# A hybrid decoder layer: SiLU as one ScalarE function, chained opening loads, gate and up side by side, a later plan of side slabs, a halved last block

## The chip, the cores and the metric

One Trainium2 chip; the kernel runs on 8 of its cores at once, each with its own TensorE (matmul), VectorE, ScalarE, GpSimd and SyncE. The cores do not speak to each other. The time is the device time of the slowest core, in microseconds.

## What is computed

One layer for 8 prompts of 2048 tokens and 128 samples of 8 tokens, model width 1024, FFN width 2816. Each core has one prompt and 16 samples.

```python
def swiglu(x, w_gate, w_up, w_down):
    return (jax.nn.silu(x @ w_gate) * (x @ w_up)) @ w_down

def layer_forward(x, conv_buf, lru_h, pool_buf, mem_k, mem_v, pos0, p):
    x = x + 0.5 * swiglu(rmsnorm(x, p['ffn1_norm']), p['ffn1_w_gate'], p['ffn1_w_up'], p['ffn1_w_down'])
    h = rmsnorm(x, p['mix_norm'])
    proj = h @ p['w_in']
    u_lru, gate, u_pool = jnp.split(proj, [LRU_WIDTH, 2 * LRU_WIDTH], axis=-1)
    u_conv, conv_buf = causal_conv(u_lru, conv_buf, p['conv_w'], p['conv_b'])
    hs, lru_h = rglru(u_conv, lru_h, p['lru_wa'], p['lru_ba'], p['lru_wx'], p['lru_bx'], p['lru_lambda'])
    y_lru = jax.nn.gelu(gate) * hs
    y_pool, pool_buf = pool_mixer(u_pool, pool_buf, pos0, p['pool_w'], p['pool_scale'])
    x = x + jnp.concatenate([y_lru, y_pool], axis=-1) @ p['w_out']
    x = x + cross_attend(rmsnorm(x, p['xattn_norm']), mem_k, mem_v, p['xattn_wq'], p['xattn_wo'])
    x = x + 0.5 * swiglu(rmsnorm(x, p['ffn2_norm']), p['ffn2_w_gate'], p['ffn2_w_up'], p['ffn2_w_down'])
    return x, conv_buf, lru_h, pool_buf
```

After the layer comes a final RMSNorm. For the prompt, K and V of 256 memory tokens are computed too (`mem_kv`) and returned; the samples read theirs from a cache. The gates of the recurrence (`rglru`) use sigmoid, exp and sqrt, the other branch gelu, the attention exp, every norm a reciprocal square root, which this kernel makes of Ln and Exp.

## The kernel before

The tokens of a core lie in five blocks: A0, A1, B0, B1 of 512 tokens and S, the sample, of 128. x stays in SBUF for the whole run (`xT`, channels on partitions). An FFN works on a group of blocks together: f1 on A0, A1, S and then on B0, B1; f2 on A0, A1 and then on B0, B1, S. Its 22 hidden tiles come in thirds of 8, 7 and 7. For each hidden tile `fl` one slab of weights (gate and up, 128x2048 in bf16) is used by all blocks of the group: `gate` writes eight matmuls into one PSUM bank, `up_proj` eight into the next. The eviction `evict` is ScalarE's `tanh` (L580, tanh of x/2 into `sgt`), VectorE's `silu` (L825, (t+1)*x, which frees the gate's bank), and VectorE's `hidden` (L833, times up, into `a`). A third ends with the down projection: 8 output tiles `d` per block, each evicted by `down_x` (L841, x += 0.25 * psum; the quarter is the layer's half times the half of the tanh form).

Beside this run other strands: `memory` (K of the memory from wk, V from wv, then the folds, wq times K and wo times V, 16 groups of matmuls each, whose results go to HBM as qk_s and vo_s and come back as slabs), `block` (the mixing and the attention of a block of the prompt), `sample` (the same for S), `fresh` (the first norm of a block) and `final` (the last norm, `norm_apply` L866, and `store`). K's eight tiles are stored as pmk, V's eight as pmv, both from one staging tile `kst`: VectorE's copy of V (L885) waits until K's stores have landed. The folds have two buffers: ScalarE's eviction of the third (L621) waits until the first has landed in HBM.

PSUM has eight banks. There are ten slabs of weights; they are loaded by GpSimd's queue (q0; each load casts 1 MB of fp32 to 512 KB) in one order of its own, while x, the memory input and all stores go through SyncE's queue (q1).

The order of each engine is fixed when the program is built. A planner (`Conductor`) runs all strands against an `Estimate` that prices each instruction (`Meter`), picks at each step the engine that can start first, and there the strand of the lowest rank among those that are ready; the picks are replayed for each engine. At run time an engine goes through its list in order and waits at each semaphore. `ready` says when a strand can go on; for a slab that is the estimated landing. The price of an activation holds 1.29 us when the function is not in the set that is loaded: `sets` names for each function the sets that hold it.

In the opening, x of A0 comes in four parts (xp0 to xp3) on SyncE, TensorE runs 30 matmuls on zeros meanwhile (L331), then the norm's sum, 14 more, and the first FFN step waits for the products of the norm (`hF`, L866) two by two. `inputs` loads A1 behind the landing of slab 1, S behind that of A1, and the memory input behind the up projection of A1 in step 2.

## Time and profile before

| | us |
|---|---|
| median of 3 runs (lowest, highest) | 1382.32 (1381.30, 1384.79) |
| the profiled execution: its own time | 1382.12 |
| its span, slowest core (6) | 1380.5 |
| TensorE busy | 1331.7 (96%) |
| VectorE busy | 820.6 (59%) |
| ScalarE busy | 510.2 (37%) |
| GpSimd busy | 147.4 (11%) |
| L580 tanh x220, mean | 0.532 |
| L825 silu on VectorE x220, in all | 132.6 |
| table loads before L580, x19, in all | 24.4 |

The span is from the first to the last instruction of the slowest core; the time of an execution lies a little above it. Busy time alone does not bound anything but TensorE here; where it idles is read from its timeline, and what ended the idle time stands in square brackets behind a row. A granted clock of 1.00 is TensorE's 2.4 GHz, 0.5 is 1.2 GHz.

### The profile page before, as it was taken

The numbers are of one execution on the slowest core, as the hardware profiler recorded it, in microseconds if no ns is written. First come the engines' busy times: TensorE is split into PE (matmuls) and PEld (weight loads), VectorE is DVE, ScalarE is ACT, GpSimd is POOL, SyncE is SP. The second block draws the span as 40 slices with busy tenths as digits, with TensorE's granted clock in tenths as the row PEclk, the third lists the DMA queues.
The fourth block names the chain that finished last, engine by engine and source line by source line (L and its number), as shares of the span: only waits on it lengthen the run. The fifth ranks groups of instructions, "written<-read, shape, count | busy, mean of one in ns | idle before, by whom it ended". The sixth has DMA issues, their size and how long they took to land.

```text
span 1380.5 us, 24234 instructions; the slowest of 8 cores (1368.5 to 1380.5 us)
## 1 busy us (share of the span) xinstructions
PE 1331.7 (96%) x7808; PEld 687.9 (50%) x7952; DVE 820.6 (59%) x1558; ACT 510.2 (37%) x962; POOL 147.4 (11%) x311
## 2 busy tenths in 40 slices
PE   7899899999999999999999999999999999999996
PEld 2465454555445544555544465445544455555553
DVE  3643235458775768557587857885554774444446
ACT  2341233132553446443326553664421441010123
POOL 1021010000101110011110011111121100000000
PEclk8999999999999999999999999999999999999998
DMA  6799897532754484278866569899799774334203
GB/s 159 144 153 178 172 214 148 99 65 37 136 90 119 94 137 83 52 164 155 138 104 108 92 155 178 136 160 185 156 162 170 141 196 71 62 63 72 41 1 138
DMA packets 47497, 170.03 MB, mean 123 GB/s; under 512 B 5648, under 2 KB 7696, under 8 KB 46096
## 3 DMA queue, kind: packets, MB, share of 16 engines
q0 software_dynamic: 39600, 141.97, 58.6%
q1 hardware_dynamic: 7776, 26.50, 5.4%
q8 instruction: 70, 1.15, 0.3%
q14 instruction: 51, 0.42, 0.1%
HBM read 277.75 MB, written 15.87 MB: 213 GB/s over the span
## 4 chain that ended last, share of the span: by engine, by line
PE 91%; DMA 4%; DVE 2%; issue 1%; ACT 1%; SPq 0%; DVEq 0%; ACTq 0%
PE psb L322 85%; PE psb L475 4%; DMA qk_s<-R 2%; DMA pmk<-R 1%; DMA xT<-x 1%; DVE hF L866 1%; PE psb L518 1%; DVE xT L866 1%; PE psb L545 0%; PE psb L531 0%; ACT R L621 0%; DVE yM L848 0%; DVE hM L856 0%; PE psb L554 0%; DVE sgt L825 0%
## 5 line engine op out<-in xcount | busy, mean ns | idle before, releaser
L322 PE MATMUL psb<-hF,slab 128*128 128x512 bf16 (+1 forms) x3443 | 659.4, 348 | 6.6 <-DVE hF L866 2.1
L322 PEld LDWEIGHTS psb<-hF,slab 128*128 128x128 bf16 x3520 | 314.0, 98 | 330.4 <-issue 11.1
L322 PE MATMUL psb<-a,slab 128*128 128x512 bf16 (+1 forms) x1717 | 328.6, 348 | 2.8 <-issue 0.9
L580 ACT ACTIVATE sgt<-psb 128x512 f32<-128x512 f32 (+1 forms) x220 | 116.6, 532 | 413.1 <-PE psb L322 403.3
L825 DVE SCALAR_TENSOR_TENSOR sgt<-sgt,psb 128x512 f32<-128x512 f32 (+1 forms) x220 | 132.6, 606 | 193.5 <-ACT sgt L580 192.8
L322 PEld LDWEIGHTS psb<-a,slab 128*128 128x128 bf16 x1760 | 156.8, 98 | 161.4 <-issue 3.5
L841 DVE SCALAR_TENSOR_TENSOR xT<-psb,xT 128x512 f32<-128x512 f32 (+1 forms) x240 | 143.5, 609 | 130.8 <-PE psb L322 129.0
L833 DVE TENSOR_TENSOR a<-sgt,psb 128x512 bf16<-128x512 f32 (+1 forms) x220 | 132.4, 606 | 61.7 <-PE psb L322 48.8
L322 PE MATMUL psb<-hM,slab 128*128 128x512 bf16 x374 | 83.8, 379 | 0.5
L586 ACT ACTIVATE hM<-xT 128x512 bf16<-128x512 f32 (+1 forms) x85 | 48.1, 595 | 64.7 <-DVE xT L841 36.0
L322 PEld LDWEIGHTS psb<-hM,slab 128*128 128x128 bf16 x384 | 37.5, 98 | 45.4
L322 PE MATMUL psb<-slab,hM 128*128 128x256 bf16 x512 | 57.9, 273 | 0.7 <-issue 0.7
L322 PE MATMUL psb<-yM,slab 128*128 128x512 bf16 x251 | 55.8, 379 | 0.3
L475 PE MATMUL psb<-yM,slab 128*128 128x512 bf16 x251 | 55.6, 379 | 0.3
L322 PEld LDWEIGHTS psb<-slab,hM 128*128 128x128 bf16 x512 | 49.8, 98 | 9.0 <-issue 1.3
L866 DVE SCALAR_TENSOR_TENSOR hF<-xT,gains_s,rstd 128x512 bf16<-128x512 f32 (+1 forms) x80 | 48.7, 664 | 6.2 <-ACT rstd L595 6.2
L1115 POOL DMA_DIRECT2D slab<-f1gu x44 | 23.4, 533 | 224.2 <-PE psb L322 188.0
L1115 POOL DMA_DIRECT2D slab<-f2gu x44 | 23.3, 529 | 197.6 <-PE psb L322 181.4
L944 DVE SCALAR_TENSOR_TENSOR R<-R,vec_s 128x512 f32<-128x512 f32 x48 | 35.9, 750 | 12.9 <-ACT R L668 9.4
L772 ACT ACTIVATE R<-psb,nmx,rsx 128x256 f32<-128x256 f32 x64 | 35.3, 563 | 20.0 <-DVE nmx L1067 17.6
L1062 DVE TENSOR_REDUCE nmx<-psb 128x2 f32<-128x512 f32 x40 | 26.9, 687 | 24.7 <-PE psb L322 23.3
L580 ACT ACT_TABLE_LOAD x19 | 24.4, 1283 | 45.1 <-PE psb L322 41.4
(176 smaller groups left out, 1011.0 us busy)
## 6 DMA issues: line engine op xcount, KB each, us to landing
slab<-f1gu POOLq DMA_DIRECT2D x44, 512.0 KB, 6.5
slab<-f2gu POOLq DMA_DIRECT2D x44, 512.0 KB, 7.0
slab<-win POOLq DMA_DIRECT2D x30, 512.0 KB, 6.3
slab<-wout POOLq DMA_DIRECT2D x20, 512.0 KB, 5.9
slab<-qk_s POOLq DMA_DIRECT2D x16, 512.0 KB, 4.8
slab<-vo_s POOLq DMA_DIRECT2D x16, 512.0 KB, 6.0
slab<-ck POOLq DMA_DIRECT2D x16, 512.0 KB, 7.8
slab<-cv POOLq DMA_DIRECT2D x16, 512.0 KB, 7.4
```

The costliest lines, as they stand in the source:

```text
L322: ins = self.pe.matmul(out, l, r, start=(i == 0), stop=(i == len(pairs) - 1))
L475: ins = self.pe.matmul(ps[:, 0:W], v[:, k, (d % 2) * 128:(d % 2) * 128 + 128], y[:, k, 0:W], start=(i == 0), stop=(i == 7))
L580: e.activation(C.sgt[i][:, 0:W], C.psb[slot[0]][:, 0:W], AF.Tanh, scale=0.5).then_inc(*self.up("tanh", "t", F, t, fl, b))
L586: e.activation(sq[:, c, 0:W], C.X[b][:, c, :], AF.Square).then_inc(*self.up("sqa", "sq", nid, c))
L772: ins = e.activation(C.P[k][:, i * 256:(i + 1) * 256], C.psb[slots[i // 2][0]][:, (i % 2) * 256:(i % 2) * 256 + 256], AF.Exp, scale=1.0 if ...
L825: e.scalar_tensor_tensor(s, s, 1.0, C.psb[slot[0]][:, 0:W], ALU.add, ALU.mult).then_inc(*self.taken(slot, "s", F, t, fl, b))
L833: e.tensor_tensor(C.a[:, fl, f0:f0 + W], C.sgt[i][:, 0:W], C.psb[slot[0]][:, 0:W], ALU.mult).then_inc(*self.taken(slot, "a", F, t, fl, b))
L841: e.scalar_tensor_tensor(x, C.psb[slot[0]][:, 0:W], 0.25, x, ALU.mult, ALU.add).then_inc(*self.taken(slot, "x", F, t, b, d))
L866: ins = e.scalar_tensor_tensor(x if dst is None else dst(c), x, C.gains[:, gi, c:c + 1], rs, ALU.mult, ALU.mult)
L944: ins = e.scalar_tensor_tensor(cv, u[:, k:k + 512], C.convw[:, c, k:k + 1], cv, ALU.mult, ALU.add)
L1062: ins = e.reduce_max(C.nmx[k][:, 2 * i:2 * i + 2], C.psb[slots[i][0]][:, :].rearrange("p (a m) -> p a m", a=2), axis=AX.X, negate=True)
L1115: self.pool.dma_start(out=self.C.slabs[i][:, 0:n], in_=src[:, 0:n]).then_inc(*self.dma("w%d" % i, "slab", key))
```

## The change

Six things change.

1. The FFN's gate: ScalarE computes `Silu` in one activation and frees the gate's bank; VectorE's `silu` is gone; `down_x` scales by 0.5. In the planner's `sets` the function has a set of its own.
2. The opening loads: slab 0 waits for xp1, slab 1 for slab 0, slab 2 for slab 1, slab 3 for A1; A1 waits for slab 0.
3. For the first hidden tile of an FFN block (t = 0, fl = 0) gate and up are issued side by side, one matmul of each in turn, as the products of the norm arrive.
4. The planner takes a slab that belongs to no FFN as there 3.0 us after its estimated landing.
5. The last down projection of f2 on B1 is cut into two halves of 256 columns, B1a and B1b: first all eight tiles of the first half, then of the second. Each half has its own final norm and stores; the stores write pieces of 256 columns.
6. The planner's price of a GpSimd tensor_tensor is gone; GpSimd has none in either order.

```diff
-WHOLE = ("F1A0", "ZB1", "ZS")
+WHOLE = ("F1A0", "ZB1a", "ZB1b", "ZS")
...
+    def abreast(self, F, t, fl, b, key, slots, nid):
...
+        for k in range(8):
+            if k % 2 == 0:
+                self.pe.wait_ge(*self.ev("h", nid, k // 2))
+            for i in range(2):
+                ins = self.pe.matmul(ps[i][:, 0:W], v[:, i, k, :], C.hF[:, k, f0:f0 + W], start=(k == 0), stop=(k == 7))
+                if k == 7:
+                    ins.then_inc(*self.filled(slots[i], "gu" if i else "gfull", F, t, fl, b))
...
+    def down_half(self, F, t, nf, d, b, half, key, slot):
+        C, f0 = self.C, FCOL[b] + 256 * half
...
+        self.group(ps[:, 0:256], [(dw[:, d % 2, f, :], C.a[:, f, f0:f0 + 256]) for f in range(nf)]).then_inc(*self.filled(slot, "dnh", F, t, b, half, d))
...
-    def tanh(self, F, t, fl, b, slot, i, fr):
+    def silu(self, F, t, fl, b, slot, i, fr):
...
-        e.activation(C.sgt[i][:, 0:W], C.psb[slot[0]][:, 0:W], AF.Tanh, scale=0.5).then_inc(*self.up("tanh", "t", F, t, fl, b))
+        e.activation(C.sgt[i][:, 0:W], C.psb[slot[0]][:, 0:W], AF.Silu).then_inc(*self.taken(slot, "s", F, t, fl, b))
...
-    def silu(self, F, t, fl, b, slot, i):
-        C, e, W = self.C, self.dve, WIDTH[b]
-        s = C.sgt[i][:, 0:W]
-        e.wait_ge(*self.ev("t", F, t, fl, b))
-        e.scalar_tensor_tensor(s, s, 1.0, C.psb[slot[0]][:, 0:W], ALU.add, ALU.mult).then_inc(*self.taken(slot, "s", F, t, fl, b))
-
...
-        e.scalar_tensor_tensor(x, C.psb[slot[0]][:, 0:W], 0.25, x, ALU.mult, ALU.add).then_inc(*self.taken(slot, "x", F, t, b, d))
+        e.scalar_tensor_tensor(x, C.psb[slot[0]][:, 0:W], 0.5, x, ALU.mult, ALU.add).then_inc(*self.taken(slot, "x", F, t, b, d))
+
+    def down_half_x(self, F, t, d, b, half, slot):
+        C, e = self.C, self.dve
+        x = C.X[b][:, d, 256 * half:256 * half + 256]
...
+        if b in ("B1a", "B1b"):
+            c0, t0 = XOFF["B1"] + 2048 * half, 256 * (b == "B1b")
+            out, x = (a[:, c0:c0 + 2048].rearrange("p (c t) -> p c t", c=4)[:, :, t0:t0 + 256] for a in (C.y_d, C.xT))
...
-        sets = {AF.Tanh: ("exp", "gelu"), AF.Exp: ("exp", "ln"), AF.Ln: ("ln",), AF.Sqrt: ("sqrt",), AF.Gelu_apprx_tanh: ("gelu",)}
+        sets = {AF.Tanh: ("exp", "gelu"), AF.Exp: ("exp", "ln"), AF.Ln: ("ln",), AF.Sqrt: ("sqrt",), AF.Silu: ("silu",), AF.Gelu_apprx_tanh: ("gelu",)}
...
-            t = max(t, at)
+            t = max(t, at + 3.0 if k[0] == "slab" and k[1][0] not in FFNS else at)
...
-        E.tanh(F, t, fl, b, gslot, i, g.fr)
-        yield need(DVE, ("t", F, t, fl, b))
-        E.silu(F, t, fl, b, gslot, i)
+        E.silu(F, t, fl, b, gslot, i, g.fr)
...
+                if first:
+                    g = yield need(PE, ("slab", key), *[("h", nid, p) for p in range(4)], banks=("main", 2), rank=rank)
+                    T.ups[F, t, fl, b] = g.slots[1]
+                    E.abreast(F, t, fl, b, key, g.slots, nid)
...
+            last = b == "B1" and F[0] == "f2" and t == 2
+            for i in range(16 if last else 8):
+                d, half = i % 8, i // 8
...
-        for b, after in (("A1", [("slab", (("f1", "A"), "gu", 1))]), ("S", [("xin", "A1")])):
+        for b, after in (("A1", [("slab", (("f1", "A"), "gu", 0))]), ("S", [("xin", "A1")])):
...
-    K.begin(slab_stream(ffn_loads(), 4, {1: [("xp", 3)], 2: [("xin", "A1")]}, 6), (1,))
+    K.begin(slab_stream(ffn_loads(), 4, {0: [("xp", 1)], 1: [("slab", (("f1", "A"), "gu", 0))], 2: [("slab", (("f1", "A"), "gu", 1))], 3: [("xin", "A1")]}, 6), (1,))
...
-    for b, buf, sq in (("A0", hM, C.hM8), ("A1", yM, C.yM8), ("B0", hM, C.hM8), ("B1", yM, C.yM8), ("S", hM, C.hM8)):
+    for b, buf, sq in (("A0", hM, C.hM8), ("A1", yM, C.yM8), ("B0", hM, C.hM8), ("B1a", yM, C.yM8), ("B1b", yM, C.yM8[:, :, 256:512]), ("S", hM, C.hM8)):
```

The first six loads on GpSimd's queue, before (s_xp3: the last part of A0's x has landed; s_xinA1: A1 has):

```order
L1115 DMA slab0<-f1gu 128x2048
L1115 DMA slab1<-f1gu 128x2048 [waits s_xp3]
L1115 DMA slab2<-f1gu 128x2048 [waits s_xinA1]
L1115 DMA slab3<-f1gu 128x2048
L1115 DMA slab4<-f1gu 128x2048
L1115 DMA slab5<-f1gu 128x2048
```

and now (s_w0, s_w1: slab 0, slab 1 have landed):

```order
L1142 DMA slab0<-f1gu 128x2048 [waits s_xp1]
L1142 DMA slab1<-f1gu 128x2048 [waits s_w0]
L1142 DMA slab2<-f1gu 128x2048 [waits s_w1]
L1142 DMA slab3<-f1gu 128x2048 [waits s_xinA1]
L1142 DMA slab4<-f1gu 128x2048
L1142 DMA slab5<-f1gu 128x2048
```

Slab 0 is no longer asked for at once, and three of the next loads wait for the one before or for A1.

TensorE from the first fold to the last, before (R,slab with 256 columns: a fold, 16 matmuls; a,slab: down projection; the last row's fourth group of four reuses the bank of the third fold's first, psb0):

```order
L322 MATMUL psb<-R,slab 128x256 x16
L322 MATMUL psb<-a,slab 128x512 x24
L322 MATMUL psb<-a,slab 128x128 x16
L322 MATMUL psb<-a,slab 128x512 x8
L322 MATMUL psb<-R,slab 128x256 x16
L322 MATMUL psb<-a,slab 128x512 x8
L322 MATMUL psb<-R,slab 128x256 x16
L322 MATMUL psb<-a,slab 128x512 x16
L322 MATMUL psb<-a,slab 128x128 x16
L322 MATMUL psb<-a,slab 128x512 x24
L322 MATMUL psb<-R,slab 128x256 x16
```

and now (the last row is the one that reuses the bank of the third fold's first group, psb7):

```order
L325 MATMUL psb<-R,slab 128x256 x16
L325 MATMUL psb<-a,slab 128x128 x16
L325 MATMUL psb<-a,slab 128x512 x16
L325 MATMUL psb<-R,slab 128x256 x16
L325 MATMUL psb<-a,slab 128x512 x16
L325 MATMUL psb<-a,slab 128x128 x16
L325 MATMUL psb<-a,slab 128x512 x8
L325 MATMUL psb<-R,slab 128x256 x16
L325 MATMUL psb<-a,slab 128x512 x24
L325 MATMUL psb<-R,slab 128x256 x8
L325 MATMUL psb<-a,slab 128x128 x8
L325 MATMUL psb<-R,slab 128x256 x4
```

The second fold is nearer to the first, and the fourth fold is cut in three; its third group and not its fourth now comes first to a bank of the third fold.

VectorE at the end of the program, before (psb,xT: an update of x; xT,gains,rstd: a product of the final norm; the widths tell B0 and B1, 512, from S, 128):

```order
L841 SCALAR_TENSOR_TENSOR xT<-psb,xT 128x512 x2
L866 SCALAR_TENSOR_TENSOR xT<-xT,gains_s,rstd 128x512 x2
L841 SCALAR_TENSOR_TENSOR xT<-psb,xT 128x512
L841 SCALAR_TENSOR_TENSOR xT<-psb,xT 128x128 x6
L866 SCALAR_TENSOR_TENSOR xT<-xT,gains_s,rstd 128x512 x2
L841 SCALAR_TENSOR_TENSOR xT<-psb,xT 128x128 x2
L866 SCALAR_TENSOR_TENSOR xT<-xT,gains_s,rstd 128x512 x10
L866 SCALAR_TENSOR_TENSOR xT<-xT,gains_s,rstd 128x128 x8
```

and now (256 columns: the halves of B1):

```order
L868 SCALAR_TENSOR_TENSOR xT<-psb,xT 128x256 x5
L893 SCALAR_TENSOR_TENSOR xT<-xT,gains_s,rstd 128x512 x2
L868 SCALAR_TENSOR_TENSOR xT<-psb,xT 128x256
L861 SCALAR_TENSOR_TENSOR xT<-psb,xT 128x128 x6
L893 SCALAR_TENSOR_TENSOR xT<-xT,gains_s,rstd 128x512 x2
L861 SCALAR_TENSOR_TENSOR xT<-psb,xT 128x128 x2
L893 SCALAR_TENSOR_TENSOR xT<-xT,gains_s,rstd 128x256 x16
L893 SCALAR_TENSOR_TENSOR xT<-xT,gains_s,rstd 128x128 x8
```

The third pair of B0's products stood ahead of the last two updates of S, and now the fourth; behind them stood two products of B0 and eight of B1 with 512 columns, and now sixteen with 256.

## Rows read from the trace of the kernel before

**Rows 1.** The page, part 1: busy time, share of the span, instructions.

```profile
PE 1331.7 (96%) x7808; PEld 687.9 (50%) x7952; DVE 820.6 (59%) x1558; ACT 510.2 (37%) x962; POOL 147.4 (11%) x311
```

**Rows 2.** The view by cores: span, mean granted clock.

```profile
core 0: 1372.2 us, clock 0.989
...
core 6: 1380.5 us, clock 0.987
core 7: 1368.5 us, clock 0.990
```

**Rows 3.** TensorE's timeline, opening, core 6: start, us, what, [idle before <-releaser].

```profile
17.07 3.57 PE L322 MATMUL psb<-hM,onesm 128*128 128x512 bf16 x8 [5.57 <-ACT hM L586]
...
27.80 7.46 PE L322 MATMUL psb<-hF,slab 128*128 128x512 bf16 x26 [0.73 <-DVE hF L866]
39.80 1.86 PE L322 MATMUL psb<-yM,onesm 128*128 128x512 bf16 x4 [4.55 <-DVE yM L856]
...
53.32 0.38 PE L322 MATMUL psb<-hS,onesm 128*128 128x128 bf16 x4 [1.18 <-DVE hS L856]
```

**Rows 4.** The timeline of the other engines, opening, core 6.

```profile
16.13 0.53 POOL L1115 DMA_DIRECT2D slab<-f1gu  x1 [13.48 <-DMA xT<-x]
...
22.05 9.76 SPq L1142 DMA_DIRECT2D xT<-x  x2
22.26 5.39 DVE L866 SCALAR_TENSOR_TENSOR hF<-xT,gains_s,rstd 128x512 bf16<-128x512 f32 x8 [3.08 <-ACT rstd L595]
```

**Rows 5.** The DMA view, 7 to 9 us, then loads issued from 15 to 17.

```profile
q0 software_dynamic: 68, 0.28, 92.9%
...
slab<-f1gu POOLq DMA_DIRECT2D x1, 512.0 KB, 5.8
```

**Rows 6.** TensorE's timeline around 120 and 160 us, core 6.

```profile
119.69 2.95 PE L322 MATMUL psb<-R,slab 128*128 128x256 bf16 x16 [2.45 <-DVE R L885]
...
161.64 1.01 PE L322 MATMUL psb<-R,slab 128*128 128x256 bf16 x4 [6.69 <-ACT R L621]
```

**Rows 7.** The chain that ended last, same stretch: start, us, what.

```profile
99.19 19.84 DMA pmk<-R
...
132.97 27.60 DMA qk_s<-R
```

**Rows 8.** The DMA view, 125 to 133 us, core 6: packets, MB; loads, us to landing.

```profile
q0 software_dynamic: 301, 1.10, 92.6%
q1 hardware_dynamic: 300, 0.27, 12.6%
...
slab<-wo POOLq DMA_DIRECT2D x2, 512.0 KB, 13.2
```

**Rows 9.** The same view and stretch, core 5.

```profile
q1 hardware_dynamic: 719, 0.66, 26.1%
...
slab<-wo POOLq DMA_DIRECT2D x2, 512.0 KB, 9.7
```

**Rows 10.** TensorE's timeline, full clock, core 6.

```profile
84.92 1.89 PE L322 MATMUL psb<-hF,slab 128*128 128x512 bf16 x8
86.65 1.91 PE L322 MATMUL psb<-R,slab 128*128 128x256 bf16 x16
```

**Rows 11.** Groups by line and form, core 6: xcount | busy, mean ns | idle before.

```profile
L580 ACT ACTIVATE sgt<-psb 128x512 f32<-128x512 f32 x176 | 104.8, 596 | 350.2 <-PE psb L322 342.0 <-remote 4.5 <-DVE a L833 3.4
...
L580 ACT ACT_TABLE_LOAD x19 | 24.4, 1283 | 45.1 <-PE psb L322 41.4 <-remote 3.3
...
L841 DVE SCALAR_TENSOR_TENSOR xT<-psb,xT 128x512 f32<-128x512 f32 x192 | 132.2, 690 | 128.4 <-PE psb L322 127.9
...
L841 DVE SCALAR_TENSOR_TENSOR xT<-psb,xT 128x128 f32<-128x128 f32 x48 | 12.7, 284 | 2.4 <-PE psb L322 1.1 <-issue 0.5
```

**Rows 12.** VectorE's timeline, the tail, core 6.

```profile
1368.14 8.80 DVE L866 SCALAR_TENSOR_TENSOR xT<-xT,gains_s,rstd 128x512 f32<-128x512 f32 x18
```

**Rows 13.** Busy time by stretch, core 6: PE, PEld, DVE, ACT, POOL, clock, DMA.

```profile
740.00:760.00 20.00, 19.79 (x93) 8.86 (x94) 16.82 (x32) 17.00 (x27) 1.58 (x3) 1.00 0.61 104
```

More of the change, by code:

```diff
@@ L116, in allocate @@
     C.psb = [es.enter_context(nc.psum_tensor(f"psb{i}", [128, 512], F32)) for i in range(8)]
[L118 removed]
+    C.X = {b: C.xT[:, XOFF[b]:XOFF[b] + 8 * WIDTH[b]].rearrange("p (c t) -> p c t", c=8) for b in MATE}
+    C.X["B1a"], C.X["B1b"] = C.X["B1"][:, :, 0:256], C.X["B1"][:, :, 256:512]
     C.convw = C.vec[:, 20:36].rearrange("p (c k) -> p c k", c=4)
@@ L337, in gate @@
         g = w[:, 0:1024].rearrange("p (k c) -> p k c", k=8)
-        self.group(ps[:, 0:W], [(g[:, k, :], C.hF[:, k, f0:f0 + W]) for k in range(8)], nid).then_inc(*self.filled(slot, "gfull", F, t, fl, b))
+        self.group(ps[:, 0:W], [(g[:, k, :], C.hF[:, k, f0:f0 + W]) for k in range(8)]).then_inc(*self.filled(slot, "gfull", F, t, fl, b))
     def up_proj(self, F, t, fl, b, key, slot):
@@ L1518, in opening, with down_half_evict @@
         E.warm(30, True)
+    def down_half_evict(F, t, d, b, half, slot):
+        yield need(DVE, ("dnh", F, t, b, half, d))
+        E.down_half_x(F, t, d, b, half, slot)
     def ffn_block(F, b, bi, blocks):
@@ L1536, in ffn_block @@
                     spent(key, ("gu", F, t, fl, b))
-            for d in range(8):
+            last = b == "B1" and F[0] == "f2" and t == 2
+            for i in range(16 if last else 8):
+                d, half = i % 8, i // 8
                 key = (F, "d", t, d // 2)
-                rank = (5, PHASE[F], t, 1, bi if t == 2 else d // 2, d if t == 2 else bi)
+                rank = (5, PHASE[F], t, 1, bi if t == 2 else d // 2, i if t == 2 else bi)
+                if last:
+                    g = yield need(PE, ("slab", key), *([("a", F, t, f, b) for f in range(nf)] if i == 0 else ()), banks=("main", 1), rank=rank)
+                    E.down_half(F, t, nf, d, b, half, key, g.slots[0])
+                    K.begin(down_half_evict(F, t, d, b, half, g.slots[0]), (0, PHASE[F]))
+                    if d % 2 and half:
+                        used[key] = used.get(key, 0) + 1
+                        if used[key] == len(blocks):
+                            spent(key, ("dnh", F, t, b, half, d))
+                    continue
                 g = yield need(PE, ("slab", key), *([("a", F, t, f, b) for f in range(nf)] if d == 0 else ()), banks=("main", 1), rank=rank)
@@ L2063, in final @@
         F = ("f2", "B" if b == "S" else b[0])
-        yield from squares(nid, b, sq, xs(F, 2, b), buf)
+        yield from squares(nid, b, sq, xs(F, 2, b), buf if b != "B1b" else None)
         yield from summed(nid, b, sq)
-        buf.give(0, ("sum", nid))
+        if b != "B1b":
+            buf.give(0, ("sum", nid))
         yield from products(nid, 5, b, None, [], lambda part: K.begin(store(b, nid, part // 2), (3,)) if part % 2 else None)
```

52 lines of the change are left out of this document (34 added, 18 removed).

## The prediction

> **What bounds the kernel now.** I read the page first. TensorE is busy 1331.7 of 1380.5 us [rows 1], so at most 48.8 us can be won by filling its idle time, and a little where its clock stood at 1.2 instead of 2.4 GHz. Nothing in the change takes matmul work away: by the order, the two programs hold the same columns, only the last block is cut in half. So the question is where TensorE waits. The view by cores comes next [rows 2]: core 6 ends at 1380.5, and by that view 1, 2 and 4 lie within 1.2 us of it, while 0, 3, 5 and 7 end between 1368.5 and 1372.2. The reported time is that of the slowest, so what separates the two groups is worth about 10 us by itself. The timeline of TensorE then gives the waits one by one, and there are four of them.
>
> (1) The opening. TensorE waits for the norm sum of block A0 until 17.07, for the first products of the norm until 27.80, 4.55 us for the sum of A1 at 39.80 and 1.18 us at 53.32 [rows 3]. Behind this stand transfers: slab 1 is asked for only when the last part of x has landed, at 16.13, A1 only when slab 1 has, at 22.05, and the products take 5.39 us [rows 4]. In the stretch in which the last parts of x should arrive, slab 0's packets hold 92.9% of the DMA engines [rows 5].
>
> (2) 2.45 us at 119.69, for VectorE's copy of a V tile [rows 6], which waits for the stores of K, 19.84 us under way [rows 7].
>
> (3) 6.69 us at 161.64, for a ScalarE eviction of the folded matrix [rows 6], which waits for the store of the first fold, 27.60 us under way [rows 7]. The four 256-column matmuls behind it take 1.01 us, 0.25 each, where such a one is 0.11 at full rate, half of 1.73/8 [rows 6, 10]: the clock is at its lower level. Core 5's timeline has no such wait, and this is what parts the two groups of cores.
>
> (4) The tail, where VectorE works 8.80 us without a break on the last products [rows 12] and the last store follows.
>
> Everything between 180 and 1360 us idles TensorE some 0.1 us in 20, which are steps between groups, and about 5 us more in all.
>
> **The change, part by part.**
>
> *SiLU on ScalarE.* It removes 220 scalar_tensor_tensor from VectorE, 132.6 us by the page. None of it lies on TensorE's path: VectorE is at 59%, and no wait of TensorE above ends with it. No row shows the new function; its size is the old one's, so I take what the old one takes, 596 ns (the page's line for L580 has 532 with the small ones), and even twice that is covered by the 3.5 us of matmuls of one FFN step. It is worth nothing unless ScalarE becomes late. There it costs: the function shares no table with exp, so where FFN and mixing alternate each change of kind is a load. I walked ScalarE's order and counted a load wherever a function is not in the loaded set; for the old order this gives 49, the number in the trace; for the new one 101. The 52 more, at 1283 ns [rows 11], are 67 us of ScalarE, which goes from 510 to 577 us, 42%. They fall in the mixing, where it is already busy 17.00 of 20 us in the fullest stretch [rows 13]. FFN matmuls of another block cover it, and by the order every mixing block but the sample one is done more than 90 us before its result is used. The sample's norm sum now stands only 8 us of matmuls ahead of its first FFN use, before 39. I take +1.5 us for all of this, between -1 and +6.
>
> *The opening.* Slab 0 is now asked for on the landing of the second part of x (about 8.5 us), so the last two parts have the engines to themselves. Slab 0 should need 6 to 7 us, as slab 1, alone, took 5.8 [rows 5], and is there at 15, before the first product at 20. The last part of x can come at most 3.3 us sooner, slab 0's share. Then slab 1 and A1 go together at 15 instead of one after the other at 16.13 and 22.05: A1 lands near 28 instead of 31.8, and its sum, 8 us behind it in the old trace, moves from 39.8 to 32 to 36. Gate and up abreast put 16 matmuls (3.5 us) under the 5.39 us of products instead of 8; the 6 matmuls that no longer follow are 1.3 us. The price is slab 1, which shares the engines with A1 and lands at 26 to 28, when TensorE is through with slab 0 at 25. Sum: the old trace stands 25.5 us behind pure matmul time at 53.3; the new one should stand 18 to 20 behind. I take -6.5 us, between -2 and -9.
>
> *The later plan of side slabs, wait (2).* The plan now takes a slab of mixing or memory as there 3 us later. By the order, 7 groups of eight 512-column matmuls, 4 of 128 and 6 of 256 lie between the last K group and the first reuse of a V bank: 7 x 1.73 + 4 x 0.43 + 6 x 0.875 = 19.1 us [rows 10]. Now it is 8, 4 and 6, or 20.8. So 1.7 of the 2.45 us go, with the 1.7 us of slow clock that follow. I take -2.5, between 0 and -4.
>
> *Wait (3).* Here the same edit works against itself. From the first fold's last matmul to the first reuse of a bank of the third there were 10 groups of eight with 512 columns, 4 with 128 and 11 groups of four with 256 (23.8 us); now 8, 5 and 10, or 20.4. If the store takes as long as before, the wait grows by 3.5 us to about 10. But its length is a matter of traffic. On core 6, from 125 to 133 us, the slab queue moves 301 packets and the store queue 300, one for one, and a slab takes 13.2 us from issue to landing [rows 8]; the V stores, 1024 packets of 1 KB, crawl for 31 us, and the fold waits behind them. On core 5 in the same stretch slabs take 9.7 us, the slab queue runs dry now and then, and the store queue moves 719 [rows 9]. So it turns on the backlog of the slab queue. After the change the load of the memory input is triggered by a step 1.8 us of matmuls earlier, and the requests of the slabs that matter (the last of wqT, the first three of wo) come 1.8, 1.7, 6.1 and 6.1 us later. Together that is 3.5 to 8 us less latency than on core 6: 7 to 10 us, core 5's side of the line. I expect the wait gone on all cores, or below 2 us: -8.5 (6.7 and what the half clock costs, 1.6 to 2).
>
> *The halved last block.* Matmul time stays, and the last products end on VectorE, which has almost no gap from 1358 on; so its whole work from there counts. An update of x takes 690 ns with 512 columns and 284 with 128 [rows 11], so a half one 0.42. A wide product takes 0.67 (5.39/8 [rows 4]), the narrow ones then 0.26 (8.80 less ten wide, by 8 [rows 12]), a half one 0.40. From 1358 on there remain 7 half updates instead of 4 whole (+0.2), two half squares more (+0.3 with their issue) and 16 half products instead of 8 whole (+1.0). The last stores follow as before, in 1 KB pieces. What the halving could win is B1a's products under B1b's matmuls, but by the order they stand behind all updates. I take +1.5, between -1.5 and +3.
>
> **The sum.** 1380.5 - 6.5 - 2.5 - 8.5 + 1.5 + 1.5 = 1366.0 us span, and the profiled execution's own time lies 1.6 above its span and 0.2 under the median of the runs: **1368 us**.
>
> **A rule of the skill, weighed.** The trace shows a table load of 1283 ns with the activation right behind it, 596 ns long [rows 11]. The Trainium skill, "ScalarE: Activation LUTs", section "What ACT_TABLE_LOAD costs", adds a drain of about 1380 ns to each switch, some 2.66 us. By that the 52 switches would be an estimated 138 us of ScalarE and the second rival below would gain weight; by the trace they are 67.
>
> **Rivals.**
> *The backlog stays* (24%). The loads are later, but the reuse of the bank is nearer, and on some core the queue may not run dry. Then wait (3) is 10 us and 2 of slow clock, +3.5 instead of -8.5: 1380. With 3.5 us more gained elsewhere it would be 1376.
> *ScalarE becomes late, slower than before* (12%). In stretches like 740 to 760 it has 3 us of 20 left [rows 13]; three to four loads more in 20 us fill it, and from there on each switch delays the eviction that frees TensorE's next bank. It decides from the point where ScalarE is busy all 20 us. With 16 of the 52 switches in the open it is 20.5 us: 1368 + 20.5 = 1388.5. Against it: the plan that sets the order knows the load's cost.
> *The opening gains little* (12%). Slab 1 lands behind A1's 16 KB packets, later than 28, and TensorE waits for it instead: 1374.
>
> **Chances.** The forecast has 52%. A measurement here can tell 0.3% from no change, so under 1378.2 is faster and over 1386.5 slower: faster 0.52 + 0.12 + a third of the first rival = 0.72; slower 0.12; the same 0.16. The range takes in the forecast with its bounds and most of the first rival: 1360 to 1382.
>
> **What would show it.** Each step right: the first product matmuls near 20.6, A1's sum before 36; no or under 1 us wait on the V copy; no wait on the fold's eviction and all eight spans within 4 us of each other; about 101 table loads, ScalarE near 577 us and VectorE near 690; the tail from TensorE's last matmul to the end a little over the old 11 us. Wrong: spans still in two groups (the backlog), TensorE idle over 0.3 us per 20 between 340 and 1120 (ScalarE), or slab waits of TensorE before 40 us.

## The result and the profile after

The changed kernel takes **1369.8 us**, median of 5 executions, against 1383.3 of the kernel before. Executions in which the cores of one die show a lower granted clock, here the one at 1390.48 us, are left out of every comparison below; the other four lie between 1365.8 and 1371.3, median 1369.5. That is 13.8 us or 1.0% faster; the ratio worked out from the same executions is 0.9895, with a 95% interval of 0.9883 to 0.9907. The forecast was 1368.0. The sum came out; the terms that make it up mostly did not, and the rest of this document is about that.

The profiled execution took 1365.77 us. Part 1 of its page, slowest core, which answers to [rows 1]:

```profile
PE 1335.2 (98%) x8016; PEld 693.6 (51%) x8016; DVE 692.9 (51%) x1347; ACT 582.2 (43%) x1031; POOL 147.7 (11%) x311
```

VectorE came down by 128 us and ScalarE up by 72, as forecast (690 and 577). TensorE's idle time went from 48.8 us to 29.0. The view by cores, which answers to [rows 2]:

```profile
core 0: 1354.8 us, clock 0.996
core 1: 1360.1 us, clock 0.993
core 2: 1354.9 us, clock 0.995
core 3: 1364.2 us, clock 0.992
core 4: 1354.3 us, clock 0.996
core 5: 1358.9 us, clock 0.994
core 6: 1354.3 us, clock 0.995
core 7: 1361.5 us, clock 0.992
```

There are still two groups. Four cores end within 0.6 us of each other, the other four 4 to 10 us later. The prediction had all eight within 4 us. In the three other executions the latest core ended at 1367.6 to 1369.7, so this profile shows the split at its smallest.

TensorE's opening on core 3, beside [rows 3]: start, us, what, [idle before <-releaser].

```profile
20.61 1.93 PE L346 MATMUL psb<-hF,slab 128*128 128x512 bf16 x8
...
29.52 3.57 PE L325 MATMUL psb<-hF,slab 128*128 128x512 bf16 x8 [4.33 <-DMA slab<-f1gu]
32.89 1.91 PE L325 MATMUL psb<-yM,onesm 128*128 128x512 bf16 x4
...
37.66 5.47 PE L325 MATMUL psb<-hF,slab 128*128 128x512 bf16 x24 [0.53 <-DMA slab<-f1gu]
```

The same on core 0, of the quick group:

```profile
28.61 1.89 PE L325 MATMUL psb<-hF,slab 128*128 128x512 bf16 x8 [2.83 <-DMA slab<-f1gu]
30.62 1.02 PE L325 MATMUL psb<-yM,onesm 128*128 128x512 bf16 x4
```

The first product matmuls start at 20.6 (27.80 before) and A1's sum at 32.9 (39.80). But TensorE now waits for slab 1, 4.33 us on one core and 2.83 on the other, and the late core runs slab 1's gate at half clock, 3.57 us where the quick core needs 1.89. This already parts the cores: K's first group starts at 77.5 to 78.3 us on the late cores 1, 3, 5 and 7 and at 73.8 to 75.2 on the others, where in the kernel before it started at 80.0 to 83.2, with no such gap. The other engines there, core 3, beside [rows 4]:

```profile
8.74 0.66 POOL L1142 DMA_DIRECT2D slab<-f1gu  x1 [6.97 <-DMA xT<-x]
...
16.33 0.53 POOL L1142 DMA_DIRECT2D slab<-f1gu  x1 [6.93 <-DMA slab<-f1gu]
...
25.05 1.28 ACT L606 ACT_TABLE_LOAD   x1 [6.53 <-PE psb L346]
26.35 0.60 ACT L606 ACTIVATE sgt<-psb 128x512 f32<-128x512 f32 x1
```

Slab 0 is asked for at 8.74 and is there at 16.3; slab 1, asked for then, takes until 29 beside A1's 2 MB. The last two rows are a switch of table: load, and 20 ns later the activation.

The waits (2) and (3), core 3, beside [rows 6]:

```profile
115.52 2.82 PE L325 MATMUL psb<-a,slab 128*128 128x128 bf16 x24 [2.07 <-DVE R L912]
151.08 0.65 PE L325 MATMUL psb<-R,slab 128*128 128x256 bf16 x4 [3.65 <-ACT R L647]
```

The chain that ended last in that stretch, core 3, beside [rows 7]:

```profile
93.68 21.18 DMA pmk<-R
...
128.89 20.83 DMA qk_s<-R
```

Both waits are there, smaller than the 2.45 and 6.69 of [rows 6]. All eight cores wait for the V copy (0.43 to 2.37 us; before, all eight did too, 2.12 to 3.10). Cores 1, 3 and 5 wait for the fold's eviction, the first and last of them 1.15 and 1.04 us; before, cores 1, 2, 4 and 6 waited 5.2 to 6.8 us and core 3 1.17. The last of K's stores is no quicker than before (21.18 us, 19.84 in [rows 7]), the first fold's is (20.83, 27.60). The fold's wait is not all that is left between the two groups: core 7 has none and ends at 1361.5.

The ScalarE groups of SiLU (view by lines; 47 of all 101 table loads stand at this line, of 49 before it was 19), and ScalarE's fullest stretch of [rows 13], core 3:

```profile
L606 ACT ACTIVATE sgt<-psb 128x512 f32<-128x512 f32 (+1 forms) x220 | 116.2, 533 | 364.2 <-PE psb L325 347.8 <-DVE a L853 9.7 <-PE psb L346 5.8
...
L606 ACT ACT_TABLE_LOAD x47 | 60.3, 1283 | 70.5 <-PE psb L325 47.0 <-PE psb L346 22.9
```

```profile
740.00:760.00 20.00, 20.00 (x121) 10.14 (x120) 9.60 (x23) 18.22 (x28) 2.64 (x5) 1.00 0.60 99
340.00:1120.00 780.00, 779.83 (x4536) 394.44 (x4535) 472.19 (x901) 436.14 (x738) 100.10 (x189) 1.00 0.72 134
```

SiLU costs what the tanh did (533 ns a piece, 532 before). ScalarE is busy 18.22 of 20 us there, and TensorE 20.00: it is not kept waiting. The tail, VectorE on core 3, beside [rows 12]:

```profile
1352.63 8.51 DVE L893 SCALAR_TENSOR_TENSOR xT<-xT,gains_s,rstd 128x256 f32<-128x256 f32 x24
```

TensorE ends at 1354.0, 10.2 us ahead of the span's end, where before it was 11.0.

### The profile page after: what moved, and what is told of

Read it like the earlier page. It is cut to its first block, busy times and chain, and to the rows that moved or that the text cites. A ratio compares the mean times of both kernels' runs of the same rounds, so it can differ in the third digit from the quotient of the medians.

```text
span 1364.2 us, 24194 instructions; the slowest of 8 cores (1354.3 to 1364.2 us)
## 1 busy us (share of the span) xinstructions
PE 1335.2 (98%) x8016; PEld 693.6 (51%) x8016; DVE 692.9 (51%) x1347; ACT 582.2 (43%) x1031; POOL 147.7 (11%) x311
## 3 DMA queue, kind: packets, MB, share of 16 engines
q8 instruction: 70, 1.15, 0.3%
## 4 chain that ended last, share of the span: by engine, by line
PE 93%; DMA 6%; DVE 1%; issue 0%; ACT 0%; DVEq 0%; SPq 0%; ACTq 0%; POOLq 0%
PE psb L325 85%; PE psb L501 4%; DMA slab<-f1gu 2%; PE psb L346 2%; DMA pmk<-R 2%; DMA qk_s<-R 2%; PE psb L544 1%; DVE xT L893 1%; DMA xT<-x 0%; PE psb L571 0%; PE psb L557 0%; ACT R L647 0%; PE psb L580 0%; DVE xT L861 0%; DVE R L912 0%
## 5 line engine op out<-in xcount | busy, mean ns | idle before, releaser
L325 PE MATMUL psb<-hF,slab 128*128 128x512 bf16 (+1 forms) x3360 | 634.2, 349 | 4.9 <-DMA slab<-f1gu 4.9
L325 PEld LDWEIGHTS psb<-hF,slab 128*128 128x128 bf16 x3360 | 299.9, 98 | 316.9 <-issue 12.0
L325 PE MATMUL psb<-a,slab 128*128 128x512 bf16 (+2 forms) x1816 | 334.2, 342 | 2.1 <-DVE R L912 2.1
L325 PEld LDWEIGHTS psb<-a,slab 128*128 128x128 bf16 x1816 | 162.2, 98 | 155.9 <-issue 3.4
L861 DVE SCALAR_TENSOR_TENSOR xT<-psb,xT 128x512 f32<-128x512 f32 (+1 forms) x232 | 137.5, 606 | 124.3 <-PE psb L325 123.8
L325 PEld LDWEIGHTS psb<-yM,slab 128*128 128x128 bf16 x256 | 24.9, 98 | 30.5 <-issue 0.7
L501 PEld LDWEIGHTS psb<-yM,slab 128*128 128x128 bf16 x256 | 25.0, 98 | 30.2 <-issue 0.2
```

The costliest lines, as they stand in the source:

```text
L325: ins = self.pe.matmul(out, l, r, start=(i == 0), stop=(i == len(pairs) - 1))
L501: ins = self.pe.matmul(ps[:, 0:W], v[:, k, (d % 2) * 128:(d % 2) * 128 + 128], y[:, k, 0:W], start=(i == 0), stop=(i == 7))
L861: e.scalar_tensor_tensor(x, C.psb[slot[0]][:, 0:W], 0.5, x, ALU.mult, ALU.add).then_inc(*self.taken(slot, "x", F, t, b, d))
```

## Experiments

Three questions were open. Why does wait (3) not go, and what does it cost? What is each edit worth by itself? And could the opening be ordered better? Eight kernels undo one part or try one idea on the changed kernel or on the one before. When one of them had removed the waits and with them the scatter, four more undid single edits on top of it.

**e1, the old opening loads** (slab 0 at once, slab 1 on the last part of x, A1 on slab 1):

```diff
-for b, after in (("A1", [("slab", (("f1", "A"), "gu", 0))]), ...
+for b, after in (("A1", [("slab", (("f1", "A"), "gu", 1))]), ...
-slab_stream(ffn_loads(), 4, {0: [("xp", 1)], 1: [("slab", ...0)], 2: [("slab", ...1)], 3: [("xin", "A1")]}, 6)
+slab_stream(ffn_loads(), 4, {1: [("xp", 3)], 2: [("xin", "A1")]}, 6)
```

> The kernel after with the opening loads asked for as in the kernel before (slab 0 at once, slab 1 on the last part of x, A1 on slab 1); gate and up stay abreast. In the changed kernel the undisturbed cores end at 1354.3 to 1354.9 us and TensorE's first product matmuls stand at 20.6. My theory (the loads' order carries the opening's gain): first product matmuls back near 27, A1's norm sum back at 38 to 40, and the undisturbed cores end near 1360, 5 to 6 us later; the slowest core 1370 to 1378. Rival (most of what the opening gained came from gate and up abreast, or it is lost again at slab 1): undisturbed cores within 1.5 us of 1354.6.

Median 1374.1 us, ratio to before 0.9928 (0.9907 to 0.9949). In the profile A1's sum is back at 35.6 to 37.0, and cores 0 and 5 end at 1360.0 and 1359.9, some 5.4 us later than the changed kernel's quick ones. The loads' order carries the opening's gain. The fold's wait is at its full old size on the late cores (core 7):

```profile
36.73 1.86 PE L325 MATMUL psb<-yM,onesm 128*128 128x512 bf16 x4 [4.55 <-DVE yM L883]
...
162.62 1.87 PE L325 MATMUL psb<-R,slab 128*128 128x256 bf16 x8 [6.88 <-ACT R L647]
```

**e2, the plan without the added 3 us:**

```diff
-            t = max(t, at + 3.0 if k[0] == "slab" and k[1][0] not in FFNS else at)
+            t = max(t, at)
```

> The kernel after without the 3 us that its plan adds to the side slabs. By the order 19.2 us of matmuls then lie between the last K group and the first reuse of a V bank (21.0 in the changed kernel), and 25.3 us between the first fold's last matmul and the first reuse of a bank of the third (20.6). Theory A (distance in the plan decides both waits): the wait on the V copy grows by 1.8 us to 2.2 to 4 on every core, the wait on the fold's eviction (3.65 us on core 3, 1.0 to 1.2 on 1 and 5) is gone everywhere, and the eight spans lie within 4 us of one another, the quickest near 1356. Theory B (the backlog of the slab queue decides, and the later requests are what thinned it): with requests as early as before, half of the cores wait 5 us or more for the fold and end at 1368 or later.

Median 1373.2, ratio 0.9921 (0.9905 to 0.9937). Neither theory holds. The V copy's wait grew on every core (2.3 to 3.9 us), as A said. But with 25.3 us of matmuls between fold and reuse, more than the 23.8 of the kernel before, core 4 still waits 8.09 us and the others do not wait at all:

```profile
155.02 1.86 PE L325 MATMUL psb<-R,slab 128*128 128x256 bf16 x8 [8.09 <-ACT R L647]
```

The first fold's store took 30.00 us there, and 10.2 to 19.8 on the other cores:

```profile
123.68 30.00 DMA qk_s<-R
```

So neither the distance in the plan nor the time of the requests decides it alone; on one program the store is short or long by core, and its length makes the wait.

**e3, the last block whole:**

```diff
-WHOLE = ("F1A0", "ZB1a", "ZB1b", "ZS")
+WHOLE = ("F1A0", "ZB1", "ZS")
-            last = b == "B1" and F[0] == "f2" and t == 2
+            last = False
-("B1a", yM, C.yM8), ("B1b", yM, C.yM8[:, :, 256:512])
+("B1", yM, C.yM8)
```

> The kernel after with its last block B1 whole again, everything ahead of the last third as it is (the order of TensorE differs in 41 rows, all at the end). My prediction's term says 1.5 us quicker: undisturbed cores at 1353.0. What the trace of the changed kernel suggests instead: its tail from TensorE's last matmul to the end is 10.2 us where before had 11.0, and TensorE's waits in its last 10 us are 1.1 where before had 1.9, so whole again should be 1 to 1.6 us slower: undisturbed cores near 1355.9.

Median 1370.6, ratio 0.9902 (0.9886 to 0.9918): by the total, no difference can be told. The quick cores lie at 1354.2 to 1355.8 and the tail behind TensorE's last matmul at 10.7 to 11.2 us against 10.2 to 10.4; that favours the halving. The run also answered another question. Its first 1300 us are the changed kernel's, row for row, and yet core 7 waits twice as long for the fold as core 3 did there (timeline, then the chain):

```profile
153.65 1.01 PE L325 MATMUL psb<-R,slab 128*128 128x256 bf16 x4 [7.47 <-ACT R L647]
```

```profile
93.19 20.43 DMA pmk<-R
127.65 24.64 DMA qk_s<-R
```

The wait of one and the same program is 0 to 7.5 us, by core and execution. The time is the slowest core's, so it mostly holds a long one.

**e4, tanh on ScalarE and a product on VectorE again:**

```diff
-        e.activation(C.sgt[i][:, 0:W], C.psb[slot[0]][:, 0:W], AF.Silu).then_inc(...)
+        e.activation(C.sgt[i][:, 0:W], C.psb[slot[0]][:, 0:W], AF.Tanh, scale=0.5).then_inc(...)
...
+        e.scalar_tensor_tensor(s, s, 1.0, C.psb[slot[0]][:, 0:W], ALU.add, ALU.mult).then_inc(...)
-        e.scalar_tensor_tensor(x, C.psb[slot[0]][:, 0:W], 0.5, x, ALU.mult, ALU.add)
+        e.scalar_tensor_tensor(x, C.psb[slot[0]][:, 0:W], 0.25, x, ALU.mult, ALU.add)
```

> The kernel after with SiLU again as ScalarE's tanh and a product on VectorE; the plan then puts A1's norm sum one group later and the first side groups some 4 us later. Theory A (SiLU on ScalarE neither wins nor costs time, neither engine is late): ScalarE back to about 49 table loads and 510 us, VectorE near 820 us, undisturbed cores at 1354 to 1356. Rival (the 52 more table loads cost): undisturbed cores 2 us or more under 1354.3. Second rival (VectorE's relief was part of the gain): 2 us or more above 1355.

Median 1369.0, ratio 0.9892 (0.9876 to 0.9908), 48 table loads, ScalarE 515 us, VectorE 819. The quick cores 3, 5 and 7 end at 1355.0 to 1357.3. The plan moved with the edit: no core of e4 waits for the V copy, and five wait 4.4 to 7.4 us for the fold. The loads cost nothing that can be seen; whether VectorE's relief brings something, the fold's wait hides.

**e5, gate and up one after the other:**

```diff
-                if first:
-                    g = yield need(PE, ("slab", key), *[("h", nid, p) for p in range(4)], banks=("main", 2), rank=rank)
-                    ...
-                    E.abreast(F, t, fl, b, key, g.slots, nid)
+                g = yield need(PE, ("slab", key), *([("h", nid, p) for p in range(4)] if first else ()), banks=("main", 1), rank=rank)
+                E.gate(F, t, fl, b, key, g.slots[0], nid if first else None)
```

> The kernel after with the first gate and up of each FFN one after the other again; by the order TensorE's rows are otherwise the same (no side group moves). Theory A (abreast is a small part of the opening's gain: 8 more matmuls, 1.8 us, come under the products of the norm, and slab 1 is waited for anyway): the wait for slab 1 takes up most of it; undisturbed cores within 1 us of the changed kernel's 1354.3 to 1354.9. Theory B (my prediction's 1.3 us for the 6 matmuls that no longer follow): undisturbed cores 1 to 2 us later, 1355.5 to 1356.5.

Median 1371.1, ratio 0.9907 (0.9893 to 0.9922); quick cores 3, 4 and 7 at 1353.4 to 1354.1, so theory A: nothing is lost. The wait for slab 1 takes it up (core 0 of e5 below; in the changed kernel's profile it is 2.8 to 4.8 us on cores 0, 1, 3, 5 and 7):

```profile
25.34 2.32 PE L325 MATMUL psb<-hF,slab 128*128 128x512 bf16 x10 [0.73 <-DVE hF L893]
29.36 1.89 PE L325 MATMUL psb<-hF,slab 128*128 128x512 bf16 x8 [1.70 <-DMA slab<-f1gu]
```

**e6, K and V stored in 4 KB packets**, two stores per tensor instead of eight:

```diff
-    C.pmk_o = dout("pmk", [8, 128, 256])
+    C.pmk_o = dout("pmk", [128, 2048])
-        e.dma_start(out=C.pmk_o[c], in_=C.kst[:, c, :]).then_inc(...)
+        e.dma_start(out=C.pmk_o[:, (c - 3) * 256:(c + 1) * 256],
+                    in_=C.kst[:, c - 3:c + 1, :].rearrange("p c m -> p (c m)")).then_inc(...)
-        yield need(SP, ("kst", c))
-        E.k_out(c)
+        if c % 4 == 3:
+            yield need(SP, ("kst", c))
+            E.k_out(c)
```

(the same for V; the host turns the array back.)

> The kernel after with K and V of the memory stored in two stores of four chunks each (4 KB packets, 256 per tensor) instead of eight stores of one chunk (1 KB packets, 1024 per tensor); the output is laid out by partition for that and turned on the host. The first fold's store then follows 256 packets and not up to 1024. My theory (store and slab packets take turns one for one, so the number of store packets sets how long they take): K's stores end by 105 us instead of 114, V's by 125 instead of 136 to 145; no wait on the V copy (now 0.4 to 2.4 us) and none on the fold's eviction (3.65 us on core 3); all eight spans within 5 us of one another, the quickest at 1353.5, the slowest 1355 to 1359, and the median of the slowest 1357 to 1361. Rival (bytes or the memory's bandwidth decide, not packets): the folds' stores start when they did and some core still waits for them; median 1367 to 1371.

Median **1358.8** (1358.73 to 1358.81), ratio 0.9820 (0.9805 to 0.9834): 10.7 us under the changed kernel and the best of all. No core waits for the V copy or the fold. The place of the fold in the plan is not the reason: between the first fold's last matmul and the first reuse of a bank of the third lie 20.4 us of matmuls (core 5), 20.6 in the changed kernel. The view by cores:

```profile
core 0: 1352.4 us, clock 0.995
...
core 2: 1357.0 us, clock 0.994
...
core 5: 1357.2 us, clock 0.993
```

The DMA view from 125 to 129 us shows why. First core 3 of the changed kernel (packets, MB; store of the first fold, us to landing):

```profile
q0 software_dynamic: 175, 0.65, 90.9%
q1 hardware_dynamic: 176, 0.16, 15.2%
...
qk_s<-R SPq DMA_DIRECT2D x1, 512.0 KB, 20.8
```

then core 5 of e6:

```profile
q0 software_dynamic: 136, 0.48, 65.0%
q1 hardware_dynamic: 125, 0.46, 30.9%
...
qk_s<-R SPq DMA_DIRECT2D x1, 512.0 KB, 10.3
```

In both, about one store packet moves for each slab packet, but the store packets carry three times the bytes. What differs is how many packets stand ahead of the fold on the store queue: up to 1024 of V with 1 KB each, or 256 with 4 KB. The turns are one for one only while both queues have work: from 129 to 133 us core 3 of the changed kernel moved 109 slab packets and 689 of stores, so its backlog of 1 KB packets went at once when the slab queue ran low. Over 125 to 133 us that core moved even more bytes of stores (0.80 MB) than core 5 of e6 (0.66); by then it was late. The fold's store lands in 10.3 us and not in 20.8. Of the theory's times, K's held (its last store landed at 104.5 us on core 5); V's last one landed at about 131 us and not by 125, without harm. The edit also issues two stores where there were eight; no run parts the size of the packets from the number of issues.

Two groups of cores are left, 1352.1 to 1352.7 and 1356.3 to 1357.2 us, and the whole gap is there already at K's first group; from there on the cores differ by 0.4 us. K's first group of 16 matmuls, core 5 of e6 and then core 3:

```profile
78.37 1.91 PE L325 MATMUL psb<-R,slab 128*128 128x256 bf16 x16
```

```profile
73.77 1.91 PE L325 MATMUL psb<-R,slab 128*128 128x256 bf16 x16
```

Core 5 waited 4.27 us for slab 1 and ran its gate at half clock, core 3 waited 0.90 us.

**e7, A1 asked for on slab 1's landing:**

```diff
-for b, after in (("A1", [("slab", (("f1", "A"), "gu", 0))]), ...
+for b, after in (("A1", [("slab", (("f1", "A"), "gu", 1))]), ...
```

> The kernel after with A1 asked for when slab 1 has landed (as in the kernel before) and not when slab 0 has; slab 1 then has the DMA engines to itself. The plan answers by putting A1's norm sum behind slab 2's gate. Theory A (slab 1's share with A1 costs what it delays): slab 1 lands at 20 to 22 and TensorE does not wait for it (1.8 to 4.3 us in the changed kernel), but A1 lands 3 us or more later and its sum near 36; the offset to pure matmul time at 60 us is 13 to 16 on the cores that have 14.4 to 18.9 now. Theory B (only the place of the wait moves): offset the same within 1 us. The fold's wait stays about as in the changed kernel in either (24.0 us of matmuls between fold and reuse, 20.6 before).

Median 1369.4, ratio 0.9903 (0.9884 to 0.9923). Theory B, or worse: slab 1 is no longer waited for, but a later slab, which now comes behind A1, is, and longer (core 1):

```profile
36.12 3.57 PE L325 MATMUL psb<-hF,slab 128*128 128x512 bf16 x8 [7.16 <-DMA slab<-f1gu]
```

At the first K group the late cores stand 19.9 to 20.4 us behind pure matmul time, where the changed kernel's stand 18.1 to 18.9. (Such an offset is the time in the trace less the full-rate time of all matmuls ahead of the same place.)

**e9, the kernel before with 4 KB stores** (e6's edit, on the kernel before):

> The kernel before, unchanged but for K and V of the memory stored in 4 KB packets, two stores each. It prices what my prediction put down to waits (2) and (3) of the kernel before, 2.5 and 8.5 us. My theory: both waits gone, the late cores of the kernel before (1379.3 to 1380.5) come down by 8 to 11 us to the 1367 to 1371 of the others, which lose their small V wait (0.3 to 1.5 us): median 1369 to 1373. Rival (the backlog comes from the slab queue itself): one of the two waits stays, median 1378 or more.

Median 1371.3, ratio 0.9908 (0.9893 to 0.9923): 12.3 us under the kernel before (1383.6 beside it). The eight spans close up to 3.8 us, the outermost being:

```profile
core 0: 1365.9 us, clock 0.992
...
core 3: 1369.7 us, clock 0.990
```

So this one edit of the stores is worth nearly as much as the whole change, and it takes waits (2) and (3) away together: no core has either. (The wait on the V copy was 2.12 to 3.10 us on all eight cores of the kernel before, not the 0.3 to 1.5 that the expectation gives for four of them.)

**Single edits on top of e6.** e10 has e3's edit on e6, e11 has e4's, e12 e1's, e13 e2's. These four ran on another chip than e6; the kernel before took 1383.6 us beside either. The executions of e6 lay within 0.1 us of one another and those of e12 within 0.2, but those of e10, e11 and e13 within 1.2 to 1.7, so differences of 1 to 2 us between medians are rough. A finer measure, from the profiles: the span less the offset at the first K group leaves out all scatter ahead of that place. Over the six cores whose records are whole it agrees within 0.5 us in e6, e10, e11 and e12, and within 1.1 in e13; the means are compared below.

> The kernel of e6 (stores of K and V in 4 KB packets, whose times lay within 0.1 us of one another, 1358.77 median) with the last block whole. There the small terms can be read without the noise of the fold's wait. From the traces of e3 (whole) and the changed kernel: the stretch from TensorE's last matmul to the end 10.7 to 11.2 us against 10.2 to 10.4, and its last matmul 0.3 us later, so 0.7 us slower: median 1359.5. The prediction's term says 1.5 us quicker: 1357.3.

Median 1359.9, 1.1 us slower than e6; by the finer measure 0.8. VectorE's last products, e10 and then e6, core 2:

```profile
1344.68 8.81 DVE L893 SCALAR_TENSOR_TENSOR xT<-xT,gains_s,rstd 128x512 f32<-128x512 f32 x18
```

```profile
1345.43 8.51 DVE L893 SCALAR_TENSOR_TENSOR xT<-xT,gains_s,rstd 128x256 f32<-128x256 f32 x24
```

Whole, the products end at 1353.5 and the span 3.8 us later, at 1357.3; halved, they end at 1353.9 and the span 3.1 us later, at 1357.0.

> The kernel of e6 with SiLU again as tanh on ScalarE and a product on VectorE. From e4: between the memory block's first matmuls at 400 us and TensorE's end the offset to pure matmul time grew by 6.2 us, in the changed kernel by 5.1; the plan moves A1's sum and the side groups. My theory (SiLU on ScalarE saves about 1 us of TensorE's small stops, and its 52 table loads cost nothing): 0.5 to 1.5 us slower, median 1359.3 to 1360.3. Rival (the loads cost): 1357.8 or less. The prediction's term (+1.5 for SiLU on ScalarE) says 1357.3.

Two executions, 1359.9 and 1361.1: 1.1 and 2.3 us slower than e6; by the finer measure 1.2. So SiLU on ScalarE is worth 1.2 to 1.7. Most of it shows in the middle of the run, between 340 and 1120 us, 0.9 us: TensorE is busy 778.82 of 780 with the tanh (e4, core 3) and 779.70 with the SiLU (changed kernel, core 0), and 778.62 in the kernel before (core 5):

```profile
340.00:1120.00 780.00, 778.82 (x4545) 394.85 (x4544) 527.22 (x983) 364.28 (x683) 100.17 (x189) 1.00 0.72 134
```

```profile
340.00:1120.00 780.00, 779.70 (x4550) 395.20 (x4548) 467.75 (x890) 431.84 (x733) 100.63 (x190) 1.00 0.72 134
```

```profile
340.00:1120.00 780.00, 778.62 (x4531) 394.10 (x4530) 533.94 (x1009) 364.02 (x678) 101.33 (x192) 1.00 0.72 134
```

> The kernel of e6 with the opening loads asked for as in the kernel before, gate and up still abreast. It prices the opening without the fold's wait. From e1, whose cores stood 20.4 to 23.9 us behind pure matmul time at the first K group where e6's stand at 13.8 to 18.9: 6.5 us on the quick cores, 4.5 on the late ones, median 1363 to 1364. Rival (the opening's gain is given back at later slabs): 1361 or less.

Median 1364.5 (1364.39 to 1364.56), 5.7 us slower than e6. By the finer measure behind the first K group nothing changed (within 0.1 us), so the opening's gain is not given back at later slabs.

> The kernel of e6 without the 3 us added to the side slabs in the plan. My theory (the added 3 us helped only through the V copy's wait, which the 4 KB packets take away in either): the same within 1 us, median 1357.8 to 1359.8. Rival (the plan's distance helps by itself): 2 us or more slower, as e2 was on its quick cores (1356.3 to 1358.7 against 1354.3 to 1354.9).

Median 1360.5, 1.8 us slower than e6: between the two expectations; by the finer measure 1.1 (0.6 to 1.7 by core). The added 3 us help by more than the V copy's wait. The slower part is behind 400 us (to the last matmul of the FFN the offset grows by 5.3 to 6.3 us, e6's by 5.0 to 5.1) and in the tail (10.5 to 10.9 us against 10.2 to 10.5). What in the plan makes the difference there was not looked into.

## Why the prediction came out, and where it was wrong

| term of the sum | predicted | measured | by |
|---|---|---|---|
| opening loads | -6.5 (with abreast) | -5.7, abreast about 0 | e12, e5 |
| waits (2) and (3) | -11 | -1.6 | before less e9, 12.3; after less e6, 10.7 |
| later plan, apart from the waits | not a term | -1.8 (-1.1) | e13 |
| SiLU on ScalarE | +1.5 | -1.7 (-1.2) | e11 |
| halved last block | +1.5 | -1.1 (-0.8) | e10 |
| sum | -14.5 | -11.9, of 13.8 in all | |

In brackets stands the finer measure. The singles leave 1.9 us that no run assigns; each was undone alone, and with most of them the plan of the rest moved a little. The waits' -1.6 is a difference of two differences, each good to some half us.

*The bound and the four waits: right.* TensorE bounds the kernel, and e9 shows that waits (2) and (3) cost 12.3 us in the kernel before, where the prediction read 2.5 + 8.5 from the rows.

*The opening: the effect right, one step wrong.* The first product matmuls came at 20.1 to 21.0 as said, A1's sum at 29.9 to 33.4 (said: 32 to 36). The step that failed is slab 1, "lands at 26 to 28, when TensorE is through with slab 0 at 25": that held on cores 2, 4 and 6, where its gate starts at 25.9 to 27.6, but on core 3 it landed at 29.5, 13 us after its request, beside A1's 2 MB, and on cores 1, 5 and 7 no sooner. That is the third rival's mechanism, at work inside an opening that still gained 5.7. It also made the abreast pair worthless, and it made a new gap of 3 to 4 us between the cores, which is what e6 has left. e7, where slab 1 goes alone and is not waited for, shows that asking in the other order only moves the wait.

*Wait (2): mis-sized.* The plan put 1.7 us more between the K groups and the V bank, but K's store took 21.2 us on core 3 instead of the 19.84 of [rows 7], which takes 1.3 back. 0.43 to 2.37 us remained of 2.12 to 3.10, against "no or under 1 us".

*Wait (3): the step that failed.* "I expect the wait gone on all cores, or below 2 us: -8.5." The mechanism was right: the fold's store stands behind V's 1024 packets, which share turns with the slab queue. The inference was wrong. The later requests were to bring a slab's time from issue to landing down to 7 to 10 us; on the late cores the wo slab asked for between 125 and 133 us took 12.5 to 13.6 us, as on the late cores before (13.2 to 13.6). And the prediction took the slab queue's backlog as a threshold that a request some us later would cross for good. The trace of before had shown four cores on each side, and that was a scatter between cores, not two settings of a program. In the changed kernel the same scatter lies lower on average and still has its upper end: 0 to 3.65 us in its own profile, up to 7.47 with the same order in e3. The slowest of eight cores picks the end. Of 11 us expected, 1.6 came. This is the first rival, backlog stays (24%), which was priced at 1380; it was true of the mechanism; the time came out lower because the wait stayed under its 10 us and the other terms did better.

*SiLU on ScalarE: sign wrong, the count right.* 101 loads, 582.2 us and 692.9 us were as worked out. "It is worth nothing unless ScalarE becomes late" missed the small stops of TensorE over the middle of the run: 1.4 us of 780 in the kernel before, 1.2 in e4 and e11 with the tanh, 0.3 with the SiLU. That they come from the longer chain behind each gate (tanh, product, hidden product) is the likely reading; no run shows which link it is. The rival that ScalarE becomes late fell: busy 18.22 of 20 us, it delays nothing. The rule weighed in the prediction (the Trainium skill, "ScalarE: Activation LUTs", section "What ACT_TABLE_LOAD costs", a drain of about 1380 ns on each switch) does not show: the activation starts 20 ns after the 1.28 us load, ahead of the 14 loads at L713 ScalarE is idle 0.2 us in all, and e4, with 53 loads fewer, gained nothing beyond the scatter.

*The tail: sign wrong.* VectorE's work did grow, as counted (24 products, 16 of them at 0.40). But "VectorE has almost no gap from 1358 on; so its whole work from there counts" failed: the last product ends only 0.4 us later with the halves (1353.9 against 1353.5 on core 2 of e6 and e10), not 1.5. With the block whole (e10) VectorE stands idle 0.85 us ahead of S's last two updates; in e6 a pair of B0's products stands there and no gap is left. The step "the last stores follow as before" failed too: the end is 3.1 us behind the last product instead of 3.8. That leaves 0.3 us on this core; where the rest of the 0.8 arises was not looked into.

So the forecast's nearness is luck. It expected too much of the waits by 9.4 us and of the opening by 0.8; it expected too little of SiLU by 3.2 and of the tail by 2.6, and left out the plan's 1.8 and the 1.9 that nothing assigns. The errors of 10.2 and 9.5 us cancel to 0.7.

## What to carry to other kernels

Where stores in small packets share the DMA engines with a steady load stream, count packets, not bytes: four times larger packets, in a quarter of the stores, took the fold's store from 20.8 to 10.3 us and the kernel from 1369.5 to 1358.8. Where the time is the slowest core's and a wait differs between cores of one execution, treat it as a scatter and price its upper end; here moving instructions by a few us shifted the scatter, and shortening what was waited for removed it. And take such a noisy wait out first: with it gone, executions agreed within 0.1 to 1.7 us, and terms of about 1 us could be read from the spans less the offset at a fixed place, which the same edits on the noisy kernel did not show.
